# Index and query-index products with the contraction outermost beside the modulation tiles, and streamed passes of x1 ahead of key products

## The chip, the cores and the metric

The program runs on all 8 cores of one Trainium2 chip. All cores run the same program on their own inputs and none waits for another. Core c owns 64 tokens of the sequence in the second block and computes the first block for the tokens before them. The time is that of the slowest core, in device microseconds (us).

## The reference, cut to what matters

Two blocks of a network follow each other on a sequence of 512 tokens of width 1024, in float32. The first is a mixer with a modulated norm, the second a mixer of retention, gated linear attention and window attention with a feed-forward part.

```python
def first_block(x, c, ...):
    cond = jax.nn.silu(c)
    mod = cond @ w_ada + b_ada                      # (1, 3072)
    shift, scale, gate = jnp.split(mod, 3, axis=-1)
    h = rms_norm(x, norm_g) * (1.0 + scale[:, None, :]) + shift[:, None, :]
    proj = h @ w_in
    ssm_u, ssm_z, q, k, v, attn_z, q_idx, k_idx, w_idx = jnp.split(proj, split_points, axis=-1)
    y_ssm = s5_mixer(ssm_u, ...) * jax.nn.silu(ssm_z)
    y_attn = dsa_mixer(q, k, v, q_idx, k_idx, w_idx, ...) * jax.nn.silu(attn_z)
    x = x + gate[:, None, :] * (jnp.concatenate([y_ssm, y_attn], axis=-1) @ w_out)

def second_block(x, ...):
    proj = rmsnorm(x, norm_mix_pre) @ w_in
    # retention (rq, rk, rv, rg), gated linear attention (gq, gk, gv, gg, ga),
    # window attention (sq, sk, sv), three gates; then branches, out, feed-forward
```

## The kernel before

**Products.** Most matrix products of the first block split each float32 operand into a high and a low part and add three products (high by high, high by low, low by high). A weight tile of 1024 rows and 256 columns (1 MB) is loaded by SP (SyncE) into one of three slots of w_raw. ScalarE writes its high part into one of two slots of w_hi (`split_high`, L1338), VectorE writes the low part over the raw tile (`split_low`, L1910), and TensorE then makes 2 halves of 24 matmuls each (8 steps of the contraction, 3 products). All of TensorE's matmuls are issued by the helper in L676, so a group is told by its tiles. The tiles come in the order of the table STAGES: eight tiles of w_ada for shift and scale (`ada_shift_scale`, taken raw, without a split), k_idx (72 columns), two of q_idx, two of ssm_u, two each of q, k and v, four of w_ada for the gate (`ada_gate`, raw), two of w_glu, attn_z, ssm_z, four of w_out (out1), swa_k, swa_v, and two of gla_k.

**The start.** TensorE multiplies the eight modulation tiles by silu(c) (16 matmuls for a pair of tiles); after each pair `turned` brings the row into columns, and VectorE makes two tiles of h: modv and gs, then tval, ScalarE's h_hi (L1385), VectorE's h_lo (L2092). A tile of w_raw is free again only when TensorE has used it. After all eight, TensorE makes k_idx, then the two tiles of q_idx, then ssm_u. VectorE makes the factors of the state-space part behind the last tile of h: `state_inputs` (six operations), `input_rows` (two times six operations on 128x1024), later `output_rows` (four times six operations on 128x576).

**The middle.** TensorE computes the index scores (`relevance`) between the products of q; VectorE sums them and picks the 128 largest of each row by rounds of MAX and MATCH_REPLACE (`select_keys`). The four gate tiles go through w_raw between v and glu. On VectorE, the gate vector (modv 16:24, `mod_ready` 5) comes with the second half of glu, and TensorE waits for `mod_ready` 5 ahead of the first attention logits.

**The second block.** The weights that only a core's own tokens need come through a ring of slots: SP streams 178 steps of 512 KB (some 384 KB), in the fixed order of PASSES (swa_q, ret_gla_q, gate1, ret_g, gla_g, gate2, gate0, ret_k, branch2, gla_v, ret_v, branch1, branch0, out, six of the feed-forward, ffn_down). `own_pass` consumes eight steps with 16 matmuls. The ring has 14 slots; 10 more open when the key products gla_k are done (`RING_OPENS`), 8 more when the retention scores are (misc_full("rs1")), 4 more later. Between the passes TensorE makes the split products swa_k, swa_v and gla_k, and turns the residual x1 (`x_turned`, L1081), whose eight pieces are copied out of three banks by ScalarE and VectorE in turn (`x_copy`).

## Time and profile before

| | us |
|---|---|
| median of three runs | 715.97 |
| the three runs | 690.32, 716.19, 715.97 |
| the profiled execution, its own time | 694.83 |
| its span on the slowest core (core 3) | 693.0 |
| spans of the eight cores | 681.9 to 693.0 |
| mean granted clock of TensorE, by core | 0.965 to 0.974 |
| TensorE busy | 632.8 (91% of the span) |
| VectorE busy | 371.3 (54%) |
| ScalarE busy | 241.9 (35%) |

The profiled execution is the one that all rows are from; the two longer runs of the three are 3% longer than it. A page of the profile gives busy times, then the span in 40 slices. A timeline gives instructions in order of time; what stands in brackets is the idle time of the engine before the row and what ended it. The kernel divides into the start (0 to 107 us, modulation, index and ssm_u products), scores and selection (107 to 226), state space and glu (226 to 265), attention (265 to 357), w_out (357 to 400), the second block's mixers (400 to 604) and its output and feed-forward (604 to 693).

### The profile page before, as it was taken

How to read it: one execution, taken by the hardware profiler on the slowest of the kernel's cores; microseconds unless marked ns; L12 is line 12 of the kernel's file. 1: busy time of each engine (PE TensorE's matmuls, PEld its weight loads, DVE VectorE, ACT ScalarE, POOL GpSimd, SP SyncE). 2: the span in 40 equal slices, each digit the busy share in tenths (PEclk: the TensorE clock that was granted, in tenths of full speed). 3: DMA queues.
4: the chain of work that ended last, by engine and by line, in shares of the span. 5: the costliest groups of instructions: out<-in, count | busy, mean ns of one | idle time of the engine just before them, and what ended most of it. 6: DMA issues, size and time to landing. Idle time of an engine off the chain costs nothing.

```text
span 693.0 us, 9829 instructions; the slowest of 8 cores (681.9 to 693.0 us)
## 1 busy us (share of the span) xinstructions
PE 632.8 (91%) x3861; PEld 422.2 (61%) x3861; DVE 371.3 (54%) x781; ACT 241.9 (35%) x423; POOL 21.7 (3%) x38
## 2 busy tenths in 40 slices
PE   6678999999897997998989999989999998999975
PEld 5456786558794675665668855555589685443411
DVE  4658995699999956668865543632421112110000
ACT  4234145546501165566674325612320010010101
POOL 0000003100020000000010000000000000000000
PEclk9699899999999998999999999999999999999999
DMA  8993964401393173111079876969898999999995
GB/s 178 333 264 111 176 159 107 137 1 67 118 103 111 70 206 128 62 61 61 7 250 315 301 259 202 335 206 323 272 340 310 316 330 340 318 330 320 317 346 203
DMA packets 35757, 145.43 MB, mean 210 GB/s; under 512 B 4752, under 2 KB 5312, under 8 KB 30832
## 3 DMA queue, kind: packets, MB, share of 16 engines
q1 hardware_dynamic: 33104, 133.90, 58.9%
q0 software_dynamic: 2608, 10.91, 8.3%
q8 instruction: 30, 0.49, 0.3%
q14 instruction: 15, 0.12, 0.1%
HBM read 142.14 MB, written 3.95 MB: 211 GB/s over the span
## 4 chain that ended last, share of the span: by engine, by line
PE 59%; DVE 21%; DMA 11%; ACT 4%; issue 3%; SPq 1%; DVEq 0%; ACTq 0%
PE bank L676 54%; DMA w_raw<-wstream 6%; DMA ring_r<-own_stream 5%; DVE score L2167 3%; DVE small L2166 2%; DVE w_lo L1910 2%; PE bank L1071 2%; DVE score L2183 1%; DVE tval L1863 1%; PE bank L1000 1%; PE bank L1088 1%; ACT w_hi L1338 1%; PE bank L1081 1%; DVE sgb L2289 1%; DVE w_lo L2303 1%
## 5 line engine op out<-in xcount | busy, mean ns | idle before, releaser
L676 PE MATMUL bank<-h_hi,w_hi 128*128 128x512 f32 (+1 forms) x200 | 84.6, 423 | 8.8 <-DVE w_lo L1910 7.2
L676 PE MATMUL bank<-h_lo,w_hi 128*128 128x512 f32 (+1 forms) x200 | 80.2, 401 | 0.0
L676 PE MATMUL bank<-h_hi,w_lo 128*128 128x512 f32 (+1 forms) x200 | 80.1, 400 | 0.0
L676 PEld LDWEIGHTS bank<-h_hi,w_hi 128*128 128x128 f32 (+1 forms) x200 | 38.5, 192 | 25.5 <-issue 15.4
L1910 DVE TENSOR_TENSOR w_lo<-w_raw,w_hi 128x2048 fp32r<-128x2048 f32 (+1 forms) x17 | 36.8, 2163 | 13.7 <-ACT w_hi L1338 12.7
L676 PEld LDWEIGHTS bank<-h_hi,w_lo 128*128 128x128 f32 (+1 forms) x200 | 38.4, 192 | 9.3
L676 PEld LDWEIGHTS bank<-h_lo,w_hi 128*128 128x128 f32 (+1 forms) x200 | 38.6, 193 | 7.4
L676 PE MATMUL bank<-ring_r,own_x 128*64 128x512 f32 x176 | 41.3, 604 | 0.0
L1338 ACT CAST w_hi<-w_raw 128x2048 fp32r<-128x2048 f32 (+1 forms) x21 | 38.2, 1818 | 6.9 <-DMA w_raw<-wstream 5.8
L676 PE MATMUL bank<-y_hi,w_hi 128*128 128x512 f32 x80 | 32.3, 404 | 1.9 <-DVE y_lo L1936 1.9
L676 PE MATMUL bank<-y_hi,w_lo 128*128 128x512 f32 x80 | 31.2, 391 | 0.0
L676 PE MATMUL bank<-y_lo,w_hi 128*128 128x512 f32 x80 | 31.2, 390 | 0.0
L2166 DVE MAX8 small<-score 128x8 f32<-128x256 f32 (+2 forms) x48 | 26.8, 558 | 1.4
L676 PEld LDWEIGHTS bank<-ring_r,own_x 128*64 128x64 f32 x176 | 13.0, 138 | 22.9 <-issue 22.8
L2167 DVE MATCH_REPLACE8 score<-small,score 128x256 f32<-128x256 f32 (+2 forms) x48 | 26.0, 542 | 0.0
L2644 DVE RECIPROCAL small<-small 128x1 f32<-128x1 f32 x3 | 0.5, 164 | 43.1 <-ACTq L1817 43.1
L1870 DVE SCALAR_TENSOR_TENSOR f_own<-bank,small,sg 128x512 f32<-128x512 f32 (+1 forms) x3 | 2.1, 707 | 37.2 <-PE bank L676 37.2
L676 PE MATMUL bank<-w_hi,h_hi 128*128 128x256 f32 x64 | 19.3, 302 | 2.3 <-DVE w_lo L1910 2.3
L1484 ACT ACTIVATE sgb<-bank 128x128 f32<-128x128 f32 (+3 forms) x32 | 13.1, 436 | 21.9 <-PE bank L676 13.4
L676 PE MATMUL bank<-w_raw,silu_w 128*32 128x256 f32 x128 | 11.2, 478 | 10.2 <-DMA w_raw<-wstream 10.2
L676 PEld LDWEIGHTS bank<-y_hi,w_hi 128*128 128x128 f32 x80 | 15.0, 188 | 7.3 <-DVE y_lo L1936 3.6
L2183 DVE SCALAR_TENSOR_TENSOR score<-sgb,wi,score 128x128 f32<-128x128 f32 (+3 forms) x28 | 15.4, 551 | 6.5 <-ACT sgb L1484 5.6
(450 smaller groups left out, 1275.8 us busy)
## 6 DMA issues: line engine op xcount, KB each, us to landing
ring_r<-own_stream SPq DMA_DIRECT2D x76, 512.0 KB, 12.5
w_raw<-wstream SPq DMA_DIRECT2D x34, 1024.0 KB, 7.2
w_raw<-own_stream SPq DMA_DIRECT2D x24, 512.0 KB, 18.8
ring_h<-own_stream SPq DMA_DIRECT2D x24, 512.0 KB, 16.8
ring_x<-own_stream SPq DMA_DIRECT2D x18, 512.0 KB, 11.8
ring_w<-own_stream SPq DMA_DIRECT2D x16, 512.0 KB, 18.0
ring_r<-own_stream SPq DMA_DIRECT2D x9, 384.0 KB, 16.2
bias_rows<-bias_table POOLq DMA_DIRECT2D x1, 2560.0 KB, 22.1
```

Of the source, the lines that this page charges most:

```text
L676: return pe.matmul(out, lhsT, rhs, start=start, stop=stop)
L1000: ins = pe.transpose(bank[PT_BANKS[r]][:, s * P:s * P + P], prob(i, qt)[:, s * P:s * P + P], ident)
L1071: ins = pe.matmul(own_bank(name)[by_half(h // 2), h % 2 * 256:h % 2 * 256 + 256], xT[:, m, h * OWN:h * OWN + OWN], ring_at(step)[:, h * 25 ...
L1081: ins = pe.transpose(misc(name)[:, i * P:i * P + P], x, ident)
L1088: pe.transpose(bank[0][:, 0:P], ident, ident)
L1338: act.copy(hi_of(s)[:, 0:kt, :], w_raw[:, i % RAW_SLOTS, 0:kt, :]).then_inc(w_high, 1)
L1484: act.activation(sgb[:, i % 2, 0:P * (qt + 1)], bank[REL_BANKS[i % 4]][:, 0:P * (qt + 1)], ACT.Relu).then_inc(relu_ready, 1)
L1863: settle(dve.tensor_tensor(out, a, b, op))
L1910: dve.tensor_tensor(w_low_of(s)[:, 0:kt, :], w_raw[:, i % RAW_SLOTS, 0:kt, :], hi_of(s)[:, 0:kt, :].bitcast(f32), ALU.subtract).then_inc(w ...
L2166: settle(dve.max(m8, s))
L2167: settle(dve.match_replace(s, m8, s, NEG_TAKEN))
L2183: dve.scalar_tensor_tensor(out=score[:, qt, 0:w], in0=sgb[:, i % 2, 0:w], scalar=wi[:, qt, h:h + 1], in1=score[:, qt, 0:w], op0=ALU.mult, ...
```

## The change

**In the start.** The modulation tiles get places of their own (ada_a, ada_b: four slots) instead of w_raw. SP issues between them the k_idx tile and the two q_idx tiles, these in quarters of 256 KB (two steps of the contraction each), into w_raw. ScalarE and VectorE split each quarter as it comes (`index_high`, `index_low`). TensorE makes the index products with the contraction outermost (`index_products(k)`: 15 matmuls into five banks, 6, 2, 0, 1 and 7), one step after each pair of modulation tiles, and the last four at the end. VectorE makes `state_inputs` ahead of the first modulation pair and a quarter of `input_rows` behind each. The high part of the first ssm_u tile lies in third_hi, where cl_re and cl_im lie later, so that VectorE's `output_rows` wait until the products of that tile are done. The sums for the norm's root stand ahead of the first modulation tile on TensorE. Of the constant matmuls that stand between modulation tiles 18 fall to 4.

**In the middle.** The gate tiles go through a buffer of their own (gate_w, which holds one), with their loads behind fixed tiles in SP's queue and a wait for raw_used ahead of three of them. The first gate tile is multiplied among the value products, the fourth after the first glu tile. `mod_ready` 5 moves on VectorE from half 1 to half 2 of glu, behind the split of the first attn_z tile.

**In the second block.** The passes ret_gla_q, gate1, ret_g, gla_g, gate2 and gate0 stand ahead of products that were in front of them (swa_k's second half, alpha, swa_v, gla_k), all eight `x_turned` stand together, and the orders of ScalarE and VectorE follow. The ten slots open at step 70 instead of 62. `values_pass` waits for its inputs in pieces, branch1 gives its last step up to behind `turn("retT")`, and the copy of glaT stands ahead of ret_root on ScalarE.

The diff's core (ring names, semaphores and the queues' last parts are left out):

```diff
@@ -137,7 +137,7 @@
-for _slots, _before in ((RING_TILES, "gate2"), (RING_H, "ret_k"), (RING_XT, "gla_v")):
+for _slots, _before in ((RING_TILES, "gate0"), (RING_H, "ret_k"), (RING_XT, "gla_v")):
...
+            if s == 3:
+                return third_hi
+            return w_hi[:, (s - 1) % 2 if s < 3 else s % 2]
...
+            def ada_load(r):
+
+                to, signal, _ = ada_tile(r)
+                sp.dma_start(to[:, :, :], wstream[RAW_AT[r]].rearrange("p (t c) -> p t c", c=WC)).then_inc(signal, 16)
+            for i in range(4):
+                for r in (2 * i, 2 * i + 1):
+                    if r >= 4:
+                        sp.wait_ge(raw_used, r - 3)
+                    ada_load(r)
+                if i == 0:
+                    sp.dma_start(index_raw[:, :, :], wstream[SPLIT_AT[0]][:, 0:KT * N_IDX].rearrange("p (t c) -> p t c", c=N_IDX)
+                                 ).then_inc(slice_loaded[0], 16)
+                for s in (1, 2):
+                    sp.dma_start(raw_of(s)[:, 2 * i:2 * i + 2, :],
+                                 wstream[SPLIT_AT[s]][:, 2 * i * WC:2 * (i + 1) * WC].rearrange("p (t c) -> p t c", c=WC)
+                                 ).then_inc(slice_loaded[i], 16)
+                if i == 2:
+                    for t, src in ((c_re[:, :, :], ssm_c[0]), (c_im[:, :, :], ssm_c[1])):
+                        sp.dma_start(t, src).then_inc(in_c, 16)
...
+            gate_after = {G["k"][1].s: 8, glu: 9, glu + 1: 10, glu + 2: 11}
...
+                if s in gate_after:
+                    r = gate_after[s]
+                    if r > 8:
+                        sp.wait_ge(raw_used, r)
                     else:
-                        sp.wait_ge(raw_used, k + 1)
-                if i == 8:
...
+            def ada_pair(i):
+
                 if i >= 2:
-                    constant_products(3)
-                if i == 0:
-                    pe.wait_ge(presum_ready, 1)
-                    for t in range(TT):
-                        ins = mm(stat_bank("norm0")[:, t:t + 1], rstd[:, t * P:t * P + P], ones[:, 0:1], True, True)
-                    ins.then_inc(sq_used, 1)
+                    pe.wait_ge(mod_ready, i - 1)
+                for x in range(2):
+                    ada_groups("ada_shift_scale", 2 * i + x, silu_w, bank[4 + i % 2][:, x * WC:x * WC + WC])
+
+            def index_products(k):
+
+                gr = G["k_idx"][0]
+                if k % 2 == 0:
+                    pe.wait_ge(slice_low, k + 3)
+                pe.wait_ge(act_low, AT["norm0"] + k + 1)
+                out = bank[pbanks(gr)[0]][0:N_IDX, :]
+                mm(out, index_hi[:, k, :], h_hi[:, k, :], k == 0, False)
+                mm(out, index_hi[:, k, :], h_lo[:, k, :], False, False)
+                ins = mm(out, index_lo[:, k, :], h_hi[:, k, :], False, k == KT - 1)
+                if k == KT - 1:
+                    ins.then_inc(group_done, 2)
+                for gr in G["q_idx"]:
+                    for half in range(2):
+                        c = slice(half * P, half * P + P)
+                        wh, wl, out = hi_of(gr.s)[:, k, c], w_low_of(gr.s)[:, k, c], bank[pbanks(gr)[half]][:, :]
+                        mm(out, wh, h_hi[:, k, :], k == 0, False)
+                        mm(out, wh, h_lo[:, k, :], False, False)
+                        ins = mm(out, wl, h_hi[:, k, :], False, k == KT - 1)
+                        if k == KT - 1:
+                            ins.then_inc(group_done, 1)
+
+            ada_pair(0)
+            pe.wait_ge(rstd_ready, 1)
+            for t in range(TT):
+                ins = mm(stat_bank("norm0")[:, t * P:t * P + P], ones[:, :], rstd[:, t * P:t * P + P], True, True)
+            ins.then_inc(norm_spread, 1)
+            modulation(0)
+            constant_products(4)
+            index_products(0)
+            ada_pair(1)
+            index_products(1)
+            modulation(1)
+            ada_pair(2)
+            index_products(2)
+            modulation(2)
+            ada_pair(3)
+            index_products(3)
             modulation(3)
-
-            gr = G["k_idx"][0]
-            b = pbanks(gr)
-            pe.wait_ge(w_low, gr.s + 1)
-            wh, wl = narrow(w_hi[:, gr.s % 2]), narrow(w_low_of(gr.s))
-            for k in range(KT):
-                pe.wait_ge(act_low, AT["norm0"] + k + 1)
-                out = bank[b[0]][0:N_IDX, :]
-                mm(out, wh[:, k, :], h_hi[:, k, :], k == 0, False)
-                mm(out, wh[:, k, :], h_lo[:, k, :], False, False)
-                ins = mm(out, wl[:, k, :], h_hi[:, k, :], False, k == KT - 1)
-            ins.then_inc(group_done, 2)
-            gemm_half(G["q_idx"][0], 0, "fm", h_hi, h_lo, quarters=first_low)
-            gemm_half(G["q_idx"][0], 1, "fm", h_hi, h_lo)
+            for k in range(4, KT):
+                index_products(k)
...
             def key_scale(c):
 
+                if c == 1:
+                    ada_groups("ada_gate", 0, silu_w, bank[3][:, 0:WC])
...
-            ada_groups("ada_gate", 3, silu_g, bank[3][:, WC:2 * WC])
             gemm(G["glu"][0], "fm", y_hi, y_lo, k0=4, need=AT["z"])
+            ada_groups("ada_gate", 3, silu_w, bank[3][:, WC:2 * WC])
+            gemm_half(G["glu"][1], 0, "fm", y_hi, y_lo, k0=4)
             pe.wait_ge(gate_row, 2)
             turned(bank[4][:, 4:8], grow[:, :])
-            gemm(G["glu"][1], "fm", y_hi, y_lo, k0=4)
+            gemm_half(G["glu"][1], 1, "fm", y_hi, y_lo, k0=4)
...
+            pe.wait_ge(root_ready, ROOT["norm1"] + 1)
+            own_pass("ret_gla_q", own_h)
             pe.wait_ge(rstd_ready, ROOT["norm1"] + 1)
             for i in range(TT):
                 mm(misc("rcol")[:, i:i + 1], rstd[0:1, i * P:i * P + P], ones[0:1, 0:1], True, True)
             for x in range(2):
                 ins = mm(misc("rcol")[by_half(x), TT:TT + 1], rstd[0:1, OWN0:SEQ], ones[0:1, 0:1], True, True)
             ins.then_inc(misc_full("rcol")[0], 1)
-            pe.wait_ge(root_ready, ROOT["norm1"] + 1)
             gemm_half(G["swa_k"][0], 1, "fm", g_hi, g_lo, cols=window)
             pe.wait_ge(*vector_made("ga"))
             for h in range(4):
                 alpha(h)
-            own_pass("ret_gla_q", own_h)
+            own_pass("gate1", own_h)
             pe.wait_ge(*scalar_made("swa_q"))
             turn("sqT", [sqt[:, j * P:j * P + P] for j in range(4)])
             gemm_half(G["swa_v"][0], 1, "tm", g_hi, g_lo, count=2)
-            own_pass("gate1", own_h)
-            for i in range(4):
-                x_turned(i)
-            gemm_half(G["gla_k"][0], 0, "fm", g_hi, g_lo)
-            for i in range(4, 8):
+            own_pass("ret_g", own_h)
+            for i in range(8):
                 x_turned(i)
             misc_free_for("x1t")
             for m in range(KT):
                 ins = mm(misc("x1t")[by_half(m // 4), m % 4 * P:m % 4 * P + P], xr[:, m, OWN0:SEQ], ident, True, True)
             ins.then_inc(misc_full("x1t")[0], 1)
-            own_pass("ret_g", own_h)
-            gemm_half(G["gla_k"][0], 1, "fm", g_hi, g_lo)
-            pe.wait_ge(*scalar_made("ret_gla_q"))
-            turn("qT", [rgq[:, h * P:h * P + P] for h in range(4)])
             own_pass("gla_g", own_h)
             pe.wait_ge(*scalar_made("sqT"))
             pe.wait_ge(*vector_made("swa_k1"))
             for r in range(2):
                 window_logits(0, r)
-            gemm_half(G["gla_k"][1], 0, "fm", g_hi, g_lo)
+            gemm_half(G["gla_k"][0], 0, "fm", g_hi, g_lo)
+            own_pass("gate2", own_h)
             for r in range(2):
                 window_logits(1, r)
-            own_pass("gate2", own_h)
-            gemm_half(G["gla_k"][1], 1, "fm", g_hi, g_lo)
+            gemm_half(G["gla_k"][0], 1, "fm", g_hi, g_lo)
+            pe.wait_ge(*scalar_made("ret_gla_q"))
+            turn("qT", [rgq[:, h * P:h * P + P] for h in range(4)])
+            own_pass("gate0", own_h)
             probs_turned(0, 0)
             probs_turned(0, 1)
-            own_pass("gate0", own_h)
+            gemm_half(G["gla_k"][1], 0, "fm", g_hi, g_lo)
             probs_turned(1, 0)
             probs_turned(1, 1)
-            pe.wait_ge(*vector_made("gla_keys3"))
...
+            def index_low(i):
+
+                ks = slice(2 * i, 2 * i + 2)
+                if i == 0:
+                    dve.wait_ge(slice_high, 1)
+                    dve.tensor_tensor(index_lo[:, :, :], index_raw[:, :, :], index_hi[:, :, :].bitcast(f32),
+                                      ALU.subtract).then_inc(slice_low, 1)
+                for s in (1, 2):
+                    dve.wait_ge(slice_high, 1 + 2 * i + s)
+                    dve.tensor_tensor(w_low_of(s)[:, ks, :], raw_of(s)[:, ks, :], hi_of(s)[:, ks, :].bitcast(f32),
+                                      ALU.subtract).then_inc(slice_low, 1)
...
+                for m in (2 * i, 2 * i + 1):
+                    input_low(m)
+                input_rows(i // 2, i % 2)
+                if i < 3:
+                    index_low(i + 1)
+            dve.wait_ge(slice_low, 9)
+            dve.nop().then_inc(w_low, 3)
...
             dve.wait_ge(wi_ready, 1)
+            dve.wait_ge(group_done, done("ssm_u", 0))
             output_rows(0, 1)
             split_low(4)
...
                     if m < 3:
                         select_keys(1)
-                    if m == 1:
+                    if m == 2:
                         dve.wait_ge(ada_done, 6)
                         dve.tensor_tensor(modv[:, 16:24], bank[4][:, 0:8], vec[:, a0 + 16:a0 + 24], ALU.add)\
```

On TensorE, in the start, the program before has a modulation tile (w_raw,silu_w), then the rows into columns (ones,mrow), then only constant matmuls, and k_idx at the end (72x512):

```order
L676 MATMUL bank<-w_raw,silu_w 32x256 x8
L676 MATMUL bank<-ones 128x128 x3
L676 MATMUL bank<-w_raw,silu_w 32x256 x8
L676 MATMUL bank<-ones,mrow 128x1 x4
L676 MATMUL bank<-ones 128x128 x3
L676 MATMUL bank<-w_raw,silu_w 32x256 x8
L676 MATMUL bank<-ones 128x128 x3
L676 MATMUL bank<-ones,mrow 128x1 x4
L676 MATMUL bank<-h_hi,w_hi 72x512
```

In the changed program the same place reads, with the numbers of the banks (bank 6 is k_idx, bank 7 the last half of q_idx, and the three banks between them are left out):

```order
L712 MATMUL bank4<-ada_a,silu_w 32x256 x16
L712 MATMUL bank3<-rstd,ones 128x128 x4
L712 MATMUL bank4<-ones,mrow 128x1 x4
L712 MATMUL bank2<-ones 128x128 x4
L712 MATMUL bank6<-h_hi,index_hi 72x512
...
L712 MATMUL bank7<-h_hi,w_lo 128x512
L712 MATMUL bank5<-ada_b,silu_w 32x256 x16
L712 MATMUL bank6<-h_hi,index_hi 72x512
...
L712 MATMUL bank7<-h_hi,w_lo 128x512
L712 MATMUL bank5<-ones,mrow 128x1 x4
L712 MATMUL bank4<-ada_a,silu_w 32x256 x16
```

So each modulation pair from the second on stands behind a step of index products, and the columns of the second pair behind two.

On VectorE, around ssm_u, the program before reads (sin_t and cos_t are chunk_turns, cl_re and cl_im are output_rows, the w_lo of 128x2048 is a split_low):

```order
L1863 TENSOR_TENSOR win_im<-win_im,tmp 128x1024 [waits dve_step]
L1910 TENSOR_TENSOR w_lo<-w_raw,w_hi 128x2048 [waits dve_step,w_high]
L1863 TENSOR_TENSOR sin_t<-cst,sv 128x1024
...
L2137 COPY wi<-bank 128x32 [waits wi_psum,in_c]
L1863 TENSOR_TENSOR tmp<-c_re,pw_re 128x576 [waits wi_ready]
...
L1870 SCALAR_TENSOR_TENSOR cl_im<-tmp 128x576 [waits dve_step]
L1910 TENSOR_TENSOR w_lo<-w_raw,w_hi 128x2048 [waits w_high,dve_step]
```

and the changed one:

```order
L1966 TENSOR_TENSOR w_lo<-w_raw,third_hi 128x2048 [waits dve_step,slice_low,w_high]
L1924 TENSOR_TENSOR sin_t<-cst,sv 128x1024
...
L2195 COPY wi<-bank 128x32 [waits wi_psum,in_c]
L1924 TENSOR_TENSOR tmp<-c_re,pw_re 128x576 [waits group_done,wi_ready]
...
L1931 SCALAR_TENSOR_TENSOR cl_im<-tmp 128x576 [waits dve_step]
L1966 TENSOR_TENSOR w_lo<-w_raw,w_hi 128x2048 [waits w_high,dve_step]
```

The order of the two splits and of output_rows is the same; new is the wait for group_done (the first ssm_u tile's products) ahead of the first output_rows, and with them ahead of the second tile's split.

On TensorE, in the second block, the residual's turns (cst,xr) were in two places with a half of gla_k's first tile between them (24 matmuls, g_hi, g_lo); before, with bank numbers:

```order
L676 MATMUL bank4<-ring_r,own_x 64x512 x16
L1081 MATMUL bank6<-cst,xr 128x128 x4
L1081 MATMUL bank7<-cst,xr 128x128 x4
L1081 MATMUL bank5<-cst,xr 128x128 x4
L1081 MATMUL bank6<-cst,xr 128x128 x4
...
L1081 MATMUL bank7<-cst,xr 128x128 x4
L1081 MATMUL bank5<-cst,xr 128x128 x4
```

and in the changed program, one pass of the stream (bank3, ret_g) later:

```order
L712 MATMUL bank3<-ring_r,own_x 64x512 x8
L1139 MATMUL bank6<-cst,xr 128x128 x4
L1139 MATMUL bank7<-cst,xr 128x128 x4
L1139 MATMUL bank5<-cst,xr 128x128 x4
L1139 MATMUL bank6<-cst,xr 128x128 x4
L1139 MATMUL bank7<-cst,xr 128x128 x4
L1139 MATMUL bank5<-cst,xr 128x128 x4
```

The pieces and their banks are the same; what stands ahead of them is a pass more, and nothing stands between them.

## Rows read from the trace of the kernel before

**Rows 1.** The page: its span, granted clock and DMA share, in 40 slices.

```profile
span 693.0 us, 9829 instructions; the slowest of 8 cores (681.9 to 693.0 us)
PEclk9699899999999998999999999999999999999999
DMA  8993964401393173111079876969898999999995
```

**Rows 2.** Windows: stretch, each engine's busy us (instructions), granted clock, DMA share, GB/s.

```profile
107.00:226.00 119.00, 108.74 (x839) 82.81 (x837) 100.41 (x230) 50.81 (x85) 14.50 (x19) 0.99 0.39 95
535.00:600.00 65.00, 60.19 (x343) 39.35 (x343) 12.43 (x27) 6.29 (x15) 1.06 (x2) 1.00 0.97 314
```

**Rows 3.** Timeline of TensorE in the start: start, us, engine, line, operation, count.

```profile
33.94 1.07 PE L676 MATMUL bank<-w_raw,silu_w 128*32 128x256 f32 x16
...
36.80 1.05 PE L676 MATMUL bank<-ones,mrow 128*128 128x1 f32 x8
...
70.99 0.76 PE L676 MATMUL bank<-h_hi,w_hi 128*128 128x512 f32 x1 [3.14 <-DVE w_lo L1910]
71.55 0.63 PE L676 MATMUL bank<-h_lo,w_hi 128*128 128x512 f32 x1
71.98 0.63 PE L676 MATMUL bank<-h_hi,w_lo 128*128 128x512 f32 x1
...
76.55 0.40 PE L676 MATMUL bank<-h_lo,w_hi 128*128 128x512 f32 x1
76.78 0.40 PE L676 MATMUL bank<-h_hi,w_lo 128*128 128x512 f32 x1
```

**Rows 4.** Timeline of VectorE in the start.

```profile
26.29 0.18 DVE L2082 RECIPROCAL small<-small 128x4 f32<-128x4 f32 x1 [3.98 <-ACT small L1398]
...
33.37 0.16 DVE L1863 TENSOR_TENSOR modv<-bank,vec 128x4 f32<-128x4 f32 x1 [0.34 <-PE bank L676]
...
36.32 0.75 DVE L2092 SCALAR_TENSOR_TENSOR h_lo<-tval,modv,h_hi 128x512 fp32r<-128x512 f32 x1 [1.15 <-ACT h_hi L1385]
...
55.59 2.50 DVE L2124 TENSOR_TENSOR w_lo<-w_raw,w_hi 128x512 fp32r<-128x512 f32 x4 [1.11 <-ACT w_hi L1338]
58.23 0.43 DVE L1863 TENSOR_TENSOR bb_re<-sv,b_re 128x256 f32<-128x256 f32 x1
...
60.99 1.22 DVE L1863 TENSOR_TENSOR win_re<-bb_re,pw_re 128x1024 f32<-128x1024 f32 x1
...
83.97 0.76 DVE L1863 TENSOR_TENSOR tmp<-c_re,pw_re 128x576 f32<-128x576 f32 x1
...
88.73 2.29 DVE L1910 TENSOR_TENSOR w_lo<-w_raw,w_hi 128x2048 fp32r<-128x2048 f32 x1
```

**Rows 5.** Timeline of ScalarE: reading the last half of q_idx and of ssm_u.

```profile
84.79 0.60 ACT L1430 ACTIVATE qi<-bank 128x512 f32<-128x512 f32 x1 [4.90 <-PE bank L676]
...
106.49 0.59 ACT L1461 COPY uf<-bank 128x512 f32<-128x512 f32 x1 [2.42 <-PE bank L676]
```

**Rows 6.** Timeline of TensorE: the first half of attn_z starts.

```profile
265.05 0.77 PE L676 MATMUL bank<-h_hi,w_hi 128*128 128x512 f32 x1 [4.06 <-DVE w_lo L1910]
```

**Rows 7.** Timeline of VectorE: the split of the first attn_z tile.

```profile
262.61 2.29 DVE L1910 TENSOR_TENSOR w_lo<-w_raw,w_hi 128x2048 fp32r<-128x2048 f32 x1 [4.22 <-ACT w_hi L1338]
```

**Rows 8.** Tile w_raw from 240 to 266 us, its loads.

```profile
DMA to landing us min/median/max: 6.3/8.2/12.8
```

**Rows 9.** Timeline of TensorE in the second block: the residual's turns.

```profile
443.40 0.66 PE L1081 MATMUL bank<-cst,xr 128*128 128x128 f32 x4 [0.48 <-ACTq L1705]
...
449.91 2.03 PE L1081 MATMUL bank<-cst,xr 128*128 128x128 f32 x16 [0.38 <-DVEq L2523]
453.97 1.25 PE L676 MATMUL bank<-cst,xr 128*64 128x128 f32 x13 [2.03 <-DVEq L2523]
```

**Rows 10.** Timeline of SP: the first load into the eight slots that open late.

```profile
535.27 4.08 SPq L575 DMA_DIRECT2D ring_h<-own_stream  x8
```

**Rows 11.** Timeline of TensorE in ffn_down: the first wait for the stream.

```profile
659.45 2.28 PE L676 MATMUL bank<-ring_h,fT 128*64 128x512 f32 x8 [0.63 <-DMA ring_h<-own_stream]
```

332 lines of the change are left out of this document (156 added, 176 removed), and 6 rows, old and new, of tables (MISC, VECTOR_MADE).

## Prediction

> **What bounds the kernel now.** I read the page first [rows 1], then a table of windows by stage [rows 2], then the timelines of the stages that the change touches. In the page's slices the DMA share is high at both ends and low in the middle, and the granted clock falls in the second slice and in the fourth and fifth, where TensorE waits. Windows of the middle show TensorE 108.7 and VectorE 100.4 of 119 us busy [rows 2]: that stretch belongs to both. From 535 us on the DMA share is 0.97 to 1.00 [rows 2], and in ffn_down TensorE waits for each next load of the stream [rows 11]: there the end is set by when the stream's last 94 steps can start. The first of them, the load into the eight late slots, is issued at 535.27, when the retention scores are done [rows 10]. So a gain ahead of that point reaches the end, and one behind it does not. That covers the split waits of `values_pass`, the earlier glaT copy and the last step of branch1: TensorE's waits there become waits for the stream, and I price them at nothing.
>
> **The start: what the program gains.** One ssm_u tile takes (106.49 - 84.79) / 2 = 10.85 us, since q_idx's last half is read at 84.79 and ssm_u's last at 106.49 [rows 5]. In the changed program, counted from the same zero:
>
> VectorE begins its second part when the root is there. Before, it waited 3.98 us for it [rows 4]; the norm's sums now stand ahead of the first modulation tile, so I take these 4 us off. The factors, done at 33.0 before (0.34 us of idle ahead of the row at 33.37), are done at 29.0; `state_inputs` costs 60.99 - 58.23 = 2.76, the k_idx tile and two quarters cost 2.0 (a quarter is 2.50 / 4 = 0.63, and 576 columns 0.7) [rows 4]. The first modulation pair begins at 33.8 against 33.37, and the first h_lo, 3.7 us later before (36.32 + 0.75 - 33.37, of which about 1 us was ScalarE's delay), is there at 36.5.
>
> TensorE then has in one chain: eight steps of 15 matmuls at 0.23 us (76.55 to 76.78 [rows 3]), 27.3; three modulation pairs of two tiles, 16 matmuls in a row of 1.07 being one tile, 6.3; three `turned` at about 1.0 [rows 3]; 0.6 for the third step's h_lo. It starts behind 6 us of idle, so at half the clock: after the 3.14 us of idle at 70.99 the matmuls went by 0.43 (71.55 to 71.98) and thirteen of them took 5.56 us instead of 3.0, a loss of 2.5 [rows 3]. Sum 39.7: the index products end at 76.2, and with 0.6 for the transposes of wi and the bank that ScalarE must clear, ssm_u starts at 76.8, where it was 84.8. **8 us gained.**
>
> VectorE fits beside it: a round is 1.8 for modv, gs and two tval, 1.5 for two h_lo, three operations on 128x1024 at 1.26 and two quarters, 8.4 us; it reaches its last h_lo at 69, ahead of need. The loads fit too, if quarters of 256 KB go at the rate of whole tiles: the last modulation tile comes at 52 and is needed at 56.
>
> **The start: what it gives back.** The high part of the first ssm_u tile now lies where cl_re and cl_im are written. VectorE is through with its other work at 79 and waits for the tile's last product at 76.8 + 10.85 = 87.7. Only then come one quarter of output_rows, 88.73 - 83.97 = 4.76, and the split of the second ssm_u tile, 2.29 [rows 4]. TensorE has nothing else in its queue: it waits 7.05 us, to 94.7, loses 2.5 to the clock, and ends ssm_u at 94.7 + 10.85 + 2.5 = 108.0 against 106.5. **The start is 1.5 us slower.** Queued behind that wait are `relevance` and all of the middle, so the 1.5 goes on. What `input_rows` no longer costs behind h becomes VectorE's idle time from 79 to 87.7.
>
> A rule of the Trainium skill bears on these gaps: TensorE: Matmul & The Clock Gate, "HAM oscillation — how this bites in real kernels", says that a loop which waits between its contraction steps can fall back to the slow clock at every step. Its rival is below.
>
> **Middle.** Before, the first attn_z half waited 4.06 us for its split [rows 6], which waited for a load that took 12.8 us [rows 8]. That tile comes early now. But `mod_ready` 5 stands behind the split and a round of select_keys that ends the last row's selection. I take the fourth gate tile's landing at 254.7, since it is issued at about 244 beside POOL's load of the bias and loads there took 6.3 to 12.8 us [rows 8]. Its product ends at 255.8, ScalarE's two copies at 258.3, the split (2.29 [rows 7]) at 260.6, the selection's 3.0 at 263.6, and TensorE starts attn_z at 264.3 instead of 265.05; it is idle 1.5 us instead of 4.06, which spares the 2.5 of slow clock. **Gain 3.3**, between 0.5 (load at the 12.8 end) and 4.4 (load early).
>
> **Second block.** The turns of the residual waited 0.48 + 0.38 + 2.03 us [rows 9], for copies of ScalarE and VectorE that stood behind splits and decays; the gap of 2.03 also let the clock fall, about 1.5 us more. With a pass of the stream (7.1 us) more ahead of them both engines are free: ScalarE at about 444 and VectorE at 447, where the turns begin at 449. **Gain 4.4**, between 1.5 (new waits of that size) and 4.6. The ring doesn't starve: a pass takes 7.1 us, 8 steps at 1.6 us take 13 to come, but a product or a turn stands between passes and 14 steps lie ready at the start. The later opening of ten slots costs nothing before the late slots open, since those wait for the same retention scores.
>
> **Sum.** +1.5 - 3.3 - 4.4 = -6.2 against the profiled execution's 694.83: 688.6 us. That execution is close to the shortest of the three runs (690.32), and 3% under their median, 715.97; the forecast is for an execution like it.
>
> **Rivals.** (a) The forecast, 683 to 695. (b) Nothing of the start is given back: the index steps run at full clock (2.5), VectorE and the loads run ahead, so that ssm_u starts near 73, and the second tile starts without a clock loss (2.5): the start is then 6 faster, middle and stream bring 4.4 and 4.6, and the time is 680. The idle of 6 and 7 us against rows where 3.14 sufficed speaks against it. (c) **Slower:** the clock stays low through the index steps. I counted 13 slow matmuls of 120; each further one costs 0.2, all of them 21.4, so 710. It decides from 31 further slow matmuls on, where the 6.2 are gone. For it: the second and fourth slices of the page, where short work between waits ran at 0.6 to 0.8. Against it: from 36.5 the chain has hardly a gap over 1 us. By the skill's rule each step would start slow, and the sum would be that 710. (d) The modulation tiles come late: SP issues the last two only when TensorE is through with the third and fourth (43 to 45), and quarters may land slower. From a landing at 56 each us is lost; 8 us late gives 697. (e) The stream part brings nothing, since decays or the copies are late in the new order as well: 693.
>
> **Chances.** (a) 0.50, (b) 0.18, (c) 0.06, (d) 0.10, (e) 0.16. Faster by over 2% means under 680.9: most of (b) and the edge of (a), 0.16. Slower by over 2% means over 708.7: (c) alone, 0.05. The rest, 0.79, is within 2%, about what a measurement of this kernel can tell from no change. The range takes (a), (e), most of (d) and the upper part of (b): 680 to 698.
>
> **What would show it.** Right: VectorE's first output_rows directly behind the last product of the first ssm_u tile, TensorE idle about 7 us there, ssm_u ending at 106 to 110; TensorE idle under 2.5 us ahead of attn_z, without a slow stretch behind it; the eight turns without a gap over 0.5; the first load into the late slots at 527 to 531, and the end 150 to 155 us behind it. Wrong: index products that end after 80 or before 73, a granted clock of half in 45 to 75, waits for ring loads in 400 to 530, or an end that moves by something else than that load.

## The result, and the profile after

| | us |
|---|---|
| before, comparable executions run in turn with the changed kernel (10 of 23), median and mean | 690.39, 691.19 |
| changed kernel, comparable executions (15 of 23), median and mean | 696.81, 695.88 |
| ratio of the changed kernel to the kernel before (of the means), 95% interval | 1.0067, 1.0046 to 1.0089 |
| before, beside the first experiments (28 of 35), median | 693.15 |
| forecast against 694.83 | 688.6 (680 to 698) |

The changed kernel is 0.7% slower; the forecast was 0.9% faster. Executions over 1.5% above the fastest of their kernel, or with one half of the chip over 1% longer than the other at a lower granted clock, are left out of all ratios; the changed kernel's profiled execution is such a one, by cores 2 and 3 (707.8 and 708.3 us), so its rows are read on core 1, whose span is 688.8. The page of that core, beside [rows 1]:

```profile
PEclk9589989999999899999999999999999999998887
DMA  8983694502283262111079978999986999999994
```

Up to about 610 us its clock is that of the kernel before, with the short falls discussed below. Behind that the last slices read 8 and 7 where [rows 1] has 9: on all eight cores of this execution the granted clock is 0.81 to 0.87 from 610 to 675 us. So core 1 is undisturbed only up to there.

TensorE's start, beside [rows 3]. The index products run between the modulation tiles from 36.4, at half the clock for the first eight matmuls of the first step (13 on core 3) and at the full one from 39.9 on; they end at 75.1, behind them come wi's transposes (cst,sqb) and the first ssm_u tile. Then TensorE stands still for 7.31 us:

```profile
36.44 0.67 PE L712 MATMUL bank<-h_hi,index_hi 128*72 128x512 f32 x1 [5.70 <-DVE h_lo L2162]
...
75.04 0.41 PE L876 MATMUL bank<-cst,sqb 8*128 8x8 f32 x4
...
93.89 0.77 PE L712 MATMUL bank<-h_hi,w_hi 128*128 128x512 f32 x1 [7.31 <-DVE w_lo L1966]
94.45 0.63 PE L712 MATMUL bank<-h_lo,w_hi 128*128 128x512 f32 x1
```

VectorE in the same place, beside [rows 4]: its last operation of the start ends at 77.2, it waits 9.50 us for the first ssm_u tile's last product, makes a quarter of output_rows, and only then the split:

```profile
77.01 0.18 DVE L2195 COPY wi<-bank 128x32 f32<-128x32 f32 x1
86.69 0.76 DVE L1924 TENSOR_TENSOR tmp<-c_re,pw_re 128x576 f32<-128x576 f32 x1 [9.50 <-PE bank L712]
...
91.45 2.29 DVE L1966 TENSOR_TENSOR w_lo<-w_raw,w_hi 128x2048 fp32r<-128x2048 f32 x1
```

ScalarE, beside [rows 5]: the four halves of q_idx are read in one row from 73.8 on, ssm_u's last half at 106.98. Between them it waits 11.24 us for the first q tile:

```profile
73.81 2.49 ACT L1497 ACTIVATE qi<-bank 128x512 f32<-128x512 f32 x4 [0.18 <-PE bank L712]
...
99.75 1.92 ACT L1388 CAST w_hi<-w_raw 128x2048 fp32r<-128x2048 f32 x1 [11.24 <-DMA w_raw<-wstream]
...
106.98 0.58 ACT L1526 COPY uf<-bank 128x512 f32<-128x512 f32 x1 [2.39 <-PE bank L712]
```

The attention's beginning, on TensorE, beside [rows 6], and VectorE's split and gate vector, beside [rows 7]. TensorE waits 1.69 us for modv (L2331), which stands behind the split and a round of the selection, and from the first logits to the second it takes 7.70 us. Core 3, whose clock is still undisturbed here, waits 1.74 us at the same place and takes 6.11. The first two rows are core 1's, the last two core 3's:

```profile
264.46 0.49 PE L712 MATMUL bank<-k,q 64*128 64x128 f32 x4 [1.69 <-DVE modv L2331]
...
272.16 0.49 PE L712 MATMUL bank<-k,q 64*128 64x128 f32 x4
...
266.89 0.49 PE L712 MATMUL bank<-k,q 64*128 64x128 f32 x4 [1.74 <-DVE modv L2331]
...
273.00 0.49 PE L712 MATMUL bank<-k,q 64*128 64x128 f32 x4
```

```profile
258.92 2.29 DVE L1966 TENSOR_TENSOR w_lo<-w_raw,w_hi 128x2048 fp32r<-128x2048 f32 x1
261.13 0.69 DVE L2225 MAX8 small<-score 128x8 f32<-128x512 f32 x1
...
264.15 0.17 DVE L2331 TENSOR_TENSOR modv<-bank,vec 128x8 f32<-128x8 f32 x1
```

The residual's turns, beside [rows 9]: all 32 in one row, and no wait in front of any.

```profile
447.88 3.96 PE L1139 MATMUL bank<-cst,xr 128*128 128x128 f32 x32
451.77 1.25 PE L712 MATMUL bank<-cst,xr 128*64 128x128 f32 x13
```

SP's first load into the late slots, beside [rows 10], and the windows beside [rows 2]: in 535 to 600 TensorE is now busy 64.97 of 65 us, where it was 60.19, and the DMA share is about the same (0.99 and 0.97).

```profile
529.68 4.56 SPq L617 DMA_DIRECT2D ring_h<-own_stream  x8
```

```profile
107.00:226.00 119.00, 109.40 (x844) 83.23 (x842) 102.53 (x233) 51.19 (x84) 14.19 (x18) 0.98 0.40 99
535.00:600.00 65.00, 64.97 (x379) 40.88 (x375) 12.94 (x27) 7.19 (x17) 0.00 (x0) 1.00 0.99 325
```

One core of one execution is a thin base, as will be seen, so I read the same places in the timelines of all cores and took means. Each column is one execution; cores whose mean clock is under 0.944 are left out (8, 6, 4, 8, 8 and 8 cores are left). In the changed kernel's column the four that are left have 0.81 to 0.83 from 610 to 675 us, as said above. The first row gives where ScalarE's last read of q_idx starts; in the kernels with the new start the four reads stand together, and it is the start of the first, the last beginning 1.9 us later.

| mean over cores, us | before, as forecast from | before, run again | changed | e_mod | e_stream | e_best |
|---|---|---|---|---|---|---|
| ScalarE reads the last half of q_idx (see above) | 83.3 | 81.6 | 74.6 | 74.7 | 81.5 | 74.6 |
| reads the last half of ssm_u | 105.1 | 103.3 | 108.1 | 108.3 | 103.2 | 98.2 |
| first Toeplitz products | 224.7 | 222.9 | 227.7 | 227.9 | 222.8 | 221.7 |
| w_out begins (after its last wait) | 353.1 | 349.9 | 357.1 | 353.8 | 350.4 | 347.4 |
| first load into the late slots | 530.9 | 527.5 | 530.4 | 527.1 | 523.7 | 520.7 |
| TensorE's last product | 684.4 | 679.6 | 685.5 | 681.6 | 677.6 | 674.5 |

Against the kernel before run again, the start costs 4.8, the stretch from Toeplitz to w_out 2.4, the mixers up to the late slots give back 4.3, and behind the late slots it takes 3.0 longer (155.1 against 152.1). That last 3.0 is not the program's, as far as the record shows. The stretch takes 152.5 to 154.5 in five experiments below with the same second block (e_third, e_order, e_mod, e_spread, e_stream), and 153.6 with the second block of before (e_first, its four undisturbed cores).

### The profile page after: what moved, and what is told of

Same layout as the page of the kernel before. It is cut to its first block, busy times and chain, and to the rows that moved or that the text cites. A ratio compares the mean times of both kernels' runs of the same rounds, so it can differ in the third digit from the quotient of the medians.

```text
span 708.3 us, 9798 instructions; the slowest of 8 cores (688.5 to 708.3 us)
## 1 busy us (share of the span) xinstructions
PE 659.2 (93%) x3833; PEld 436.0 (62%) x3833; DVE 371.9 (52%) x784; ACT 245.1 (35%) x430; POOL 21.4 (3%) x37
## 4 chain that ended last, share of the span: by engine, by line
PE 67%; DVE 20%; DMA 5%; ACT 4%; issue 2%; SPq 0%; DVEq 0%; ACTq 0%
PE bank L712 61%; DMA w_raw<-wstream 4%; DVE score L2226 3%; DVE small L2225 3%; PE bank L1129 2%; PE bank L1139 2%; DVE w_lo L1966 1%; DVE score L2242 1%; DVE tval L1924 1%; PE bank L1146 1%; PE bank L1054 1%; DMA xr<-xT 1%; DVE rstd L2025 1%; DVE sgb L2348 1%; DVE w_lo L2361 1%
## 5 line engine op out<-in xcount | busy, mean ns | idle before, releaser
L712 PE MATMUL bank<-h_hi,w_hi 128*128 128x512 f32 x176 | 74.6, 424 | 7.3 <-DVE w_lo L1966 7.3
L712 PE MATMUL bank<-h_hi,w_lo 128*128 128x512 f32 x192 | 76.7, 399 | 0.0
L712 PE MATMUL bank<-h_lo,w_hi 128*128 128x512 f32 x176 | 70.5, 401 | 0.0
L712 PEld LDWEIGHTS bank<-h_hi,w_hi 128*128 128x128 f32 x176 | 34.2, 194 | 22.9 <-issue 15.9
L712 PEld LDWEIGHTS bank<-h_hi,w_lo 128*128 128x128 f32 x192 | 37.1, 193 | 8.5
L1388 ACT CAST w_hi<-w_raw 128x2048 fp32r<-128x2048 f32 (+1 forms) x18 | 32.5, 1806 | 22.9 <-DMA w_raw<-wstream 22.0
L712 PEld LDWEIGHTS bank<-h_lo,w_hi 128*128 128x128 f32 x176 | 34.2, 194 | 6.1
L1966 DVE TENSOR_TENSOR w_lo<-w_raw,w_hi 128x2048 fp32r<-128x2048 f32 (+1 forms) x15 | 32.2, 2145 | 11.0 <-ACT w_hi L1388 10.3
L712 PE MATMUL bank<-g_hi,w_hi 128*128 128x512 f32 (+1 forms) x48 | 19.0, 396 | 0.0
L712 PE MATMUL bank<-w_lo,h_hi 128*128 128x256 f32 x64 | 18.8, 294 | 0.0
```

The costliest lines, as they stand in the source:

```text
L712: return pe.matmul(out, lhsT, rhs, start=start, stop=stop)
L1388: act.copy(hi_of(s)[:, 0:kt, :], raw_of(s)[:, 0:kt, :]).then_inc(w_high, 1)
L1966: dve.tensor_tensor(w_low_of(s)[:, 0:kt, :], raw_of(s)[:, 0:kt, :], hi_of(s)[:, 0:kt, :].bitcast(f32), ALU.subtract).then_inc(w_low, 1)
```

## The experiments

All ratios are to the kernel before, run in turn with the kernel on the same chip.

**The kernel before, again.** Nothing is edited.

> The kernel before, unchanged, so that each execution shows span and granted clock of each core. Measured so far: the changed kernel's undisturbed cores (granted clock 0.965 and more) have spans of 686 to 692 us with a mean near 689, and in most of its executions one pair of cores has a granted clock of 0.91 and a span of 692 to 697. Theory 1: the 0.67% is a property of the program's order, so the kernel before shows spans near 686 on average on undisturbed cores. Rival: undisturbed cores of the kernel before also have a mean of 689 (as in its profiled execution), and what makes the changed kernel's slowest core later is the pair with the lower clock, which the kernel before has more rarely: then its executions show eight cores at 0.96 to 0.97.

Ratio 0.9994 (0.996 to 1.0028). Its spans are given by core in each execution now: cores at a clock of 0.96 or more have a mean of 686.1 us, the changed kernel's 688.9. So a loss of 2.8 us, 0.4%, is in the program. The rest of the 0.7% goes with what the rival names, though no run tests it by itself: of the changed kernel's 15 executions that count, nine have a pair of cores under a clock of 0.94 (mean time 697.3), six have none (693.7); of the 28 of the kernel before beside this experiment three have one. Four versions of the changed start (the changed kernel, e_third, e_order, e_bias) have the same mean over undisturbed cores, 688.6 to 689.2, and ratios from 1.0005 to 1.0067. So two ratios can lie 0.6% apart where the undisturbed cores do not differ, and the cores' mean stands beside the ratio below. The execution that the forecast was made from, with a mean of 689.5 over its cores, was an unusually long one of its kind: in 43 later executions of the kernel before, all with eight cores at 0.96 or more, that mean lies between 683.9 and 687.7. And in the kernel before the cores differ from the start on: in the two executions the last half of q_idx is read between 79.2 and 85.8, in the changed kernel between 73.8 and 75.5.

**A place of its own for the first ssm_u tile's high part, and no wait.**

```diff
-            (F0 + 40 * K, "third_hi", [P, KT, WC], f32r),
+            (F0 + 50 * K, "third_hi", [P, KT, WC], f32r),
...
-            dve.wait_ge(group_done, done("ssm_u", 0))
             output_rows(0, 1)
             split_low(4)
```

> The changed kernel, with the first ssm_u tile's high part in a place of its own (free until the transposed input comes) and without VectorE's wait for that tile's products ahead of output_rows. Theory 1 (the start is lost to that shared place): VectorE goes from 78.3 straight into output_rows, is through with one quarter at 83.1 and with the second tile's split at 85.4, ahead of TensorE's 87.7; TensorE's idle 7.3 us and the slow clock behind it, 2.7, are gone; ssm_u ends at 98.6 instead of 108.5, VectorE is through with output_rows at 102 and sums the first scores at about 105.5 instead of 115.3, the first Toeplitz product comes at 217 instead of 226.6, the late slots open at 520 instead of 529.7, and the span is 9 to 10 us shorter than the changed kernel's: 684 to 688 where it has 693 to 698. Rival 1: the weight tiles of q come too late for the earlier start (they wait for slots that the index products free at 76), and only 3 to 5 us reach the scores. Rival 2: the gain reaches the late slots but the stream's last 94 steps take longer, span at most 5 us shorter.

Ratio 1.0015 (0.9992 to 1.0038). Of the 10 us next to nothing came: undisturbed cores have a mean of 688.6 (688.9 in the changed kernel), and the late slots open at 530.8 on the mean (530.4). TensorE's wait ahead of the second tile is indeed nearly gone (0 to 2.1 us by core), and on core 3 its products end at 100.6. But what hid behind it comes out. ScalarE and TensorE on core 3:

```profile
106.59 1.90 ACT L1388 CAST w_hi<-w_raw 128x2048 fp32r<-128x2048 f32 x1 [16.06 <-DMA w_raw<-wstream]
108.39 0.58 ACT L1526 COPY uf<-bank 128x512 f32<-128x512 f32 x1
```

```profile
112.70 1.54 PE L888 MATMUL bank<-cst,win_re 128*128 128x128 f32 x6 [11.19 <-ACT win_re L1539]
```

In ScalarE's queue the split of the first q tile stands ahead of reading the rest of ssm_u, and that tile, issued at 75, had not landed; on the eight cores this split starts between 99.8 and 106.6. GpSimd's queue shows its rival for the DMA engines, a transfer of 2.5 MB that had 25 to 31 us from issue to landing:

```profile
75.35 0.57 POOL L673 DMA_DIRECT2D bias_rows<-bias_table  x1
```

It is issued in the same microseconds in which the index products end and free the q tile's slot. In the kernel before it is issued at 66 to 72; there TensorE reaches the end of ssm_u only at 101 to 107.

**The split ahead of the wait.**

```diff
+            split_low(4)
             dve.wait_ge(group_done, done("ssm_u", 0))
             output_rows(0, 1)
-            split_low(4)
```

> The changed kernel, with the second ssm_u tile's split ahead of VectorE's wait for the first tile's products; that wait and output_rows stay. Theory 1: TensorE's idle is gone as with the place of its own, ssm_u ends at 98.6; but VectorE makes all four quarters of output_rows and the next split from 87.7 on, 4 x 4.8 + 2.3 = 21.3 us, and reaches the scores at 109 instead of 115.3: about 6 us are gained, 3 to 4 less than with the place of its own. So in this part the scores wait for VectorE, not for TensorE. Rival: the scores wait for the transposed inputs and for TensorE alone, and both versions gain the same 10 us.

Ratio 1.0005 (0.9985 to 1.0025), undisturbed cores 688.8, ssm_u read at 107.5 on the mean of the cores, the first scores at 116.8: the same as with the place of its own, neither 6 nor 10 us. ScalarE's split of the q tile starts between 100.3 and 106.0 here: both versions end on the same late tile, and VectorE's output_rows stay hidden under it.

**The gate vector ahead of the selection.**

```diff
+                    if m == 2:
+                        dve.wait_ge(ada_done, 6)
+                        dve.tensor_tensor(modv[:, 16:24], bank[4][:, 0:8], vec[:, a0 + 16:a0 + 24], ALU.add)\
+                           .then_inc(mod_ready, 1)
                     if m < 3:
                         select_keys(1)
-                    if m == 2:
-                        ...
```

> The changed kernel, with VectorE's gate vector (mod_ready 5) ahead of the round of select_keys in half 2 of glu instead of behind it. Theory 1: the gate vector is ready at 261.4 instead of 264.3, the first logits follow the second glu tile at 262.8 without a wait (1.69 us before), the first attn_z half takes 5.6 instead of 7.35 us because the clock does not fall, and the attention ends 3.4 us earlier; late slots and end are 3.4 us earlier too. Rival: the attention is paced by VectorE, which was through with the first logits' mask at the same time in both kernels, so that TensorE only waits later, and 0 to 1 us arrive at the end of the attention.

Ratio 0.9949 (0.9928 to 0.997), against 1.0067 for the changed kernel. The ratios lie 8 us apart, but the undisturbed cores' means only 3.1 (685.9 against 688.9), about the 3.4 expected; none of its 11 executions has a pair under 0.94. The cores' mean is that of the kernel before (685.9 in the executions beside it), and yet the time is shorter, 690.2 against 692.4 us in the executions with all eight cores at 0.96 or more: the cores lie closer together (681.4 to 689.0, before 678.0 to 692.8), and the slowest one sets the time. TensorE on core 1, without a wait, 6.09 us from the first logits to the second instead of 7.70:

```profile
263.46 0.49 PE L712 MATMUL bank<-k,q 64*128 64x128 f32 x4
269.55 0.49 PE L712 MATMUL bank<-k,q 64*128 64x128 f32 x4
```

So of core 1's gain 1.7 were the wait and 1.6 the clock behind it; at w_out the mean is 3.3 us earlier (357.1 to 353.8). The length of the wait does not decide on the clock: with 1.69 to 1.74 us of idle at this place five cores of the changed kernel went on slowly (7.7 us between the logits) and core 3 did not (6.11), and in e_third it was six cores against two.

**The bias transfer behind the head rows,** in addition to the place of its own.

```diff
-            pool.wait_ge(w_high, 4)
-            pool.dma_start(bias_rows.ap(), ...).then_inc(bias_spread, 16)
-            pool.wait_ge(bias_spread, 16)
             pool.wait_ge(u_act, 4)
...
             pool.dma_start(sgb[0:HEADS, 0, :], head_rows).then_inc(heads_loaded, 16)
+            pool.dma_start(bias_rows.ap(), ...).then_inc(bias_spread, 16)
+            pool.wait_ge(bias_spread, 16)
```

> As the version with the place of its own for the first ssm_u tile's high part, and GpSimd's transfer of the bias table to all partitions (2.5 MB, issued at 74 us, 31 us to landing) behind the selection's head rows (about 150 us), where the DMA share is 0.2. In the version before this one the first q tile, issued at 75, landed only at 99.7 to 106.6, and ScalarE, which waits for that tile ahead of reading the last ssm_u banks, held the transposes back (TensorE idle 7.5 to 11.2 us). Theory 1: the tile lands by 85 to 90; ScalarE reads ssm_u's last half at 98.5; the first relevance product comes at 104 to 105 instead of 112 to 118, the Toeplitz products at 217 to 219, the late slots at 520 to 522, the span is 7 to 9 us shorter than that version's (its fast executions 692.7 to 696): 684 to 688. Rival: the transfer isn't what delays the tile (the tiles share the path with the other core of the pair), and the first relevance product stays at 110 or more.

Ratio 0.9925 (0.9885 to 0.9964). The start is as forecast: ssm_u is read at 98.1 and the scores begin at 106.1, 10 us earlier than in the changed kernel. But the Toeplitz products come at 221.1, not at 218. On all eight cores TensorE stops once in the middle of a half product of k, for 4.8 to 7.7 us, and on all eight behind the same matmul, the 850th in the trace; on core 1:

```profile
157.99 0.39 PE L711 MATMUL bank<-h_hi,w_hi 128*128 128x512 f32 x1
163.22 0.80 PE L711 MATMUL bank<-h_lo,w_hi 128*128 128x512 f32 x1 [4.84 <-issue]
```

No semaphore is waited for inside a half product, and the tile had been used by the matmul before. GpSimd's transfers hold 74 to 78% of the DMA engines from 150 to 164 us on that core.

**Both together.**

> The version with the place of its own and the moved bias transfer, together with the gate vector ahead of the round of select_keys. If the two gains lie on the same path they add: 8 to 10 us (start) and 4 to 5 us (attention, measured: 694.8 to 690.2) against the changed kernel, span 680 to 684, 1.2 to 1.8% faster than the kernel before. Rival: the later gain is already hidden by the earlier one, because the fourth gate tile's load, which waits for TensorE's products, is then late: 684 to 688.

Ratio 0.9904 (0.9859 to 0.995), median 684.38, undisturbed cores 679.4. That is less than the 1.2 to 1.8% of the first theory, and in time it is the rival's figure, 684 to 688. But the rival's reason is not in the trace: from Toeplitz to w_out it takes 125.7 us, as in e_mod (125.9). The stop in k costs its part here too, 6.6 to 8.8 us on the eight cores, and from ssm_u to Toeplitz it takes 123.5 us instead of 119.6.

**The second block's part alone,** put into the kernel before: its orders of passes and products, the ten slots at step 70, values_pass in pieces, branch1's last step, glaT's copy.

> The kernel before, with only the change's part in the second block (order of passes and products, the ten slots at step 70, values_pass in pieces, branch1's last step, glaT's copy). Theory 1: from the start of the out products to the first load into the late slots it takes 173.3 us as in the changed kernel, where the kernel before has 176.7 to 178.4: a gain of 3.4 to 5.1 that reaches the end, so the ratio to the kernel before is 0.993 to 0.996. Rival: the stream's last 94 steps take 2 to 3 us longer (changed kernel: 154 to 156 from the first late load to the last product, kernel before: 151 to 155), which is a property of this part, and 1 to 2 us are left.

Ratio 0.9935 (0.9905 to 0.9964), 4.5 us; undisturbed cores 681.4 against 685.6. From w_out's beginning to the late slots it takes 173.3 us on every core, where the kernel before needs 176.7 or 178.4; behind the late slots 153.9. The kernel before has three waits of over 0.3 us in that stretch, those of [rows 9], 2.9 us on every core, and the new order has none. Its two values go with the granted clock: behind the same wait of 2.03 us it fell on some cores and not on others. In the window from 440 to 460 us, core 2 (176.7 us) and core 3 (178.4):

```profile
440.00:460.00 20.00, 17.58 (x96) 11.47 (x95) 10.91 (x19) 4.99 (x5) 0.00 (x0) 1.00 0.71 243
440.00:460.00 20.00, 17.11 (x95) 11.50 (x93) 14.35 (x23) 8.04 (x9) 0.00 (x0) 0.91 0.68 236
```

**The start's and the middle's part alone,** with the second block of before.

> The kernel before, with only the change's parts in the start and the middle (modulation tiles with places of their own, index products with the contraction outermost, shared place of the first ssm_u tile's high part, gate tiles, mod_ready 5 behind a round of select_keys); the second block is that of before. The part in the second block alone measured 0.9935. Theory 1: the parts add, so this one is 1.0067 / 0.9935 = 1.013 times the kernel before, 8 to 10 us slower: start of the out products at 357 instead of 350 to 353, the late slots at 535 instead of 524 to 531. Rival: the start's loss is partly an effect of both parts together, through the transfers or the clock, and this one is 1.005 or less.

Ratio 1.0147 (1.0111 to 1.0182), from five executions, each with a pair of cores at a lower clock. 1.0147 x 0.9935 = 1.008, the whole change 1.0067; by the undisturbed cores' means +8.0 and -4.3, the whole change +2.8. The parts add to within 1 us.

**The late slots opened later.**

```diff
-   ... [(group_done, done("gla_k", 1)), misc_full("rs1"), misc_full("rx3")]
+   ... [(group_done, done("gla_k", 1)), misc_full("gx1"), misc_full("rx3")]
```

> The changed kernel, with the eight late slots of the stream opened when the first gx product behind branch2 is done instead of when the retention scores are, about 10.4 us later (540.1 instead of 529.7 in the changed kernel's trace). Theory 1: from there on the transfers alone set the end, so the end moves by the same 10 us, less what the DMA engines could not use before (TensorE's waits for the stream grow). Rival: the transfers have slack behind the late slots, TensorE's chain sets the end, and it moves by 0 to 5 us.

Ratio 1.0108 (1.0049 to 1.0168). The late slots open 10.5 us later (530.4 to 540.9), x2T, TensorE's first product of the feed-forward, begins at the same time (606.7 and 606.5), and the last product comes 5.3 us later; undisturbed cores' spans grow from 688.9 to 695.7. That lies between the two expectations. GpSimd's rows for the last norms, 1.3 MB, are issued when the scores are done, just as the late slots open:

```profile
529.95 0.53 POOL L703 DMA_DIRECT2D rows_a<-own_rows  x1 [170.08 <-PE bank L712]
530.47 0.54 POOL L704 DMA_DIRECT2D rows_b<-own_rows  x1
```

At the stream's 325 GB/s they are 4 us, an estimate, that in this experiment fall into the gap ahead of the slots. With them taken off, 6.5 us are left, against the 5.3 and 6.8 measured. So the end follows the late slots; that these rows are the difference was not tested by itself.

**The bias transfer moved alone.** The changed kernel, with only the transfer behind the transposed inputs' load.

> The changed kernel, with GpSimd's transfer of the bias table to all partitions behind the transposed inputs (about 125 us instead of 74); the shared place and VectorE's wait stay. Theory 1: two limits lie side by side: VectorE's wait (second ssm_u tile split at 94) and the late q tile (99.7, ScalarE). With the second gone alone the first still holds, ssm_u ends at 107 as before, and the span changes by less than 1 us. Rival: the late transfer also slows something else in the start, and 2 us or more are gained.

Ratio 1.0025 (0.9988 to 1.0062; the changed kernel's interval reaches down to 1.0046), undisturbed cores 689.2 (688.9), ssm_u read at 108.0 as in the changed kernel (108.1), the late slots at 530.2 (530.4) on the six cores at 0.96 or more. Alone it moves nothing in the timeline, as the place of its own alone hardly did; together they brought 10 us to the scores.

**All of it, with the bias transfer behind the transposed inputs.**

> The version with the place of its own and the early gate vector, with the bias transfer behind the transposed inputs (117 us) instead of behind the head rows (148 us), where it met a k tile that TensorE then waited for, 4.8 to 6.6 us at 163 to 168. Theory 1: the transfer lands by 150, the k tile issued at 148 is in time, and the middle from the first scores to the first Toeplitz product takes 111.5 us as in the kernel before, not 115.5: Toeplitz at 217.5, late slots at 516.5, fast executions at 679 to 682 instead of 684 to 685, ratio 0.983 to 0.987. Rival: now the q tile and the first gate tile, issued at 122, land late (by 145 instead of 130) and TensorE waits for the one or ScalarE for the other: no gain.

Ratio 0.9854 (0.9812 to 0.9895), median 680.42: 1.5% faster than the kernel before and 2.1% faster than the changed one by the ratios (1.7% by the undisturbed cores, 676.9 against 688.9). The stop in k is gone from all cores, and core 1's first Toeplitz products and late slots are:

```profile
218.31 0.69 PE L711 MATMUL bank<-cl_re,ga_ 64*64 64x128 f32 x4 [4.65 <-DVE k L2309]
```

```profile
517.94 4.35 SPq L617 DMA_DIRECT2D ring_h<-own_stream  x6
```

The time was as expected; the reason written ahead of it was not. No k tile was late: in e_spread and e_best it was the stop inside a product.

## Why the prediction was wrong, point by point

**The start, "1.5 us slower": the mechanism was right, the size was not.** The prediction had the index products end at 76.2, VectorE's output_rows at 87.7, TensorE idle for 7.05 and starting again at 94.7, a clock loss of 2.5 and the end at 108.0. On core 3, from which its rows came and whose clock is not yet lowered here, the changed kernel shows 76.2, 87.8, 7.31, 94.98 and 108.5, and ScalarE's read at 109.7; the mean over cores of that read is 108.1. The clock loss of 2.5 ahead of the index products is core 3's too, with 13 slow matmuls; core 1 has eight. The term that failed is the one that it was held against, 106.5. That was one of the slower cores of a long execution; the mean of the cores was 105.1 there and 103.3 in the next one. The change takes away the spread (73.8 to 75.5 at q_idx) and then makes every core wait for one chain of fixed length. Against the means the start costs 3.0 to 4.8 us. So the step that failed is the base that was taken off, and with it the +1.5 of the sum. A second limit, the late q tile, lay hidden right beside the first one; the prediction asked whether the modulation tiles could be late, but not what GpSimd issues at that moment.

**The middle, "Gain 3.3": wrong in sign.** TensorE waits for 1.69 us where 1.5 was forecast, and starts attn_z at 264.9 where 264.3 was. Two things failed. "It spares the 2.5 of slow clock" did not hold: on most cores the clock fell behind the short wait as well, 7.70 against 6.09 us. And 4.06 us [rows 6] was core 3's wait; in the same execution five cores waited 1.70 to 2.23, core 1 2.94 and core 7 0.28, and in the next one all waited 2.24 or less. The wait that the change was to shorten was on most cores hardly longer than the new one. From Toeplitz to w_out the changed kernel needs 129.4 us on the mean, the kernel before 127.0 to 128.4. e_mod, which has neither wait nor fall, needs 125.9: there the 3.3 us are.

**The second block, "Gain 4.4": right.** 4.3 to 4.5 us by the means, 4.5 us by e_stream, between the 1.5 and 4.6 given. The mechanism is that of the prediction: it had 2.9 of waits and 1.5 of clock, and the gain is 3.4 on cores where the clock had held and 5.1 where it had fallen.

**"One behind it does not" reach the end: right.** Counted from the late slots, x2T begins 76.2 us behind them instead of 81.5 (means), and the last product no earlier. The stretch behind the late slots was priced at nothing. It is 1.6 to 3.0 us longer in the changed kernel's one execution, but in the other versions with its second block it is 152.5 to 154.5, on both sides of the 153.5 that the forecast started from. So the price of nothing stands, to within the variation between executions.

**Sum.** Forecast +1.5 - 3.3 - 4.4 = -6.2. Against the execution that it started from the means give +3.0 + 1.0 - 4.5 + 1.6 = +1.1, and against the next one +5.9; the ratio of many executions says +4.6, the mean of undisturbed cores +2.8. The forecast's places in the changed program were nearly right: it put the late slots at 527 to 531 and they open at 530.4. What it subtracted them from, 535.27, was 4.4 above the mean of its own execution and 7.8 above that of the next. Nearly every sign listed under "Right" came, too, except the slow stretch ahead of attn_z, and yet the kernel is slower: the signs were places in the changed kernel, and most of the error was in the rows of the kernel before.

**The rivals.** (c), the clock low through the index steps, had no part: from 50 to 76 us the granted clock is 1.00 on core 1, with one gap of 1.0 us. (The page's slow slices that were to speak for it are the second and the fifth, 0.6 and 0.8, not the second and the fourth.) The Trainium skill, TensorE: Matmul & The Clock Gate, "HAM oscillation — how this bites in real kernels", describes a loop that waits for its data in every contraction step and so starts each one slowly. The index steps do not wait so, and the trace shows no slow step behind the first; the 710 of that rule did not apply. Behind the 7.31 us of idle at the first ssm_u tile the clock did fall, to 0.50 from 94 to 97 us, as the sum had it. (b) did not happen: its 680 us were only reached with three more edits, in e_best2. Its sum is also off: with ssm_u at 73, the 7.05 of idle and no clock loss, the start ends at 101.75, which is 4.7 ahead of 106.5 and not 6. (d) and (e) did not happen.

## What to carry to other kernels

A row from the slowest core of one execution is a poor base for a difference: read the place on every core first, and if possible in a second execution, and take the difference of means. Evening out cores is worth something by itself, as e_mod shows, since the slowest core sets the time, but it is not worth the distance to one slow core's row. Where a buffer is shared to let work start earlier, ask who writes it next and what else that writer has to do (here a split that TensorE needs). Moving that split alone gave nothing here, and it was not tried with the second limit gone. And when a wait is removed and little comes, look for the second one that ended at about the same time: here a large transfer on another queue, for which the longer chain had left room.

## What had not been expected of the hardware

TensorE stopped for 4.8 to 8.8 us on all eight cores in the middle of a product, in e_spread and in e_best, with operands in place and no wait in its queue, while a 2.5 MB transfer of GpSimd held most of the DMA engines. In all 16 cases the stop lies behind the same matmul, the 850th, while the time of it varies from 157 to 162 us. With the transfer 28 us earlier (119.6 instead of 148.0 on core 1) the stop was gone. The page's DMA list has 45 packets of "instruction" kind, and on core 1 of e_spread two of them fall into 158 to 164 us, the first one between 158 and 159, just behind the last matmul before the stop. That TensorE's own instructions were waiting behind the transfer fits all of this; no run shows it directly.

The same idle time at the same place in the program let the clock fall on some cores and not on others of one execution: 2.03 us ahead of the residual's last turns (0.91 against 1.00 in 440 to 460 us), 1.69 to 1.74 us ahead of the first logits (7.7 against 6.1 us behind it).
